# First MLP layer of a hybrid attention and RWKV block: four half-block units replaced by two nested seven-product levels

### Which function is being tuned?

```python
def _layer(x, shift_row, wkv0, attend, p):
    ...
    merged = (jax.nn.sigmoid(gate_a) * (att @ p['w_branch_a'])
              + jax.nn.sigmoid(gate_b) * (rwkv_y @ p['w_branch_b']))
    x = x + merged @ p['w_out']
    hm = _rmsnorm(x, p['norm_mlp'])
    x = x + jnp.square(jax.nn.relu(hm @ p['w_mlp_in'])) @ p['w_mlp_out']
    return x, k, v, k_idx, wkv_new, h[:, -1]
```

### What was edited?

The first layer of a round no longer runs as four units. Its 1,024 by 1,024 weights are cut into quarters of 512 by 512, combined by the outer seven-product scheme, and each outer product is done by an inner seven-product scheme: 49 products, each of four matmuls (128x128 by 128x272) into two PSUM banks. Before, a round's first layer was 56 pieces of the same size. The second layer keeps its units.

- Weights: ScalarE multiplies the quarters by the norm's gain (the activations are no longer scaled). VectorE makes four outer sums of 128x2048, and four inner sums of 128x512 for each of the seven outer products.
- Right sides: in round 0 VectorE makes 28 inner blocks of 128x544 from the outer sums, in a ring of nine slots. They and the 21 blocks that need no inner sum are stored to DRAM. Rounds 1 to 3 read all 49 back through the ring.
- Results: each product is one tile of 128x544, eight of a round copied by ScalarE, 41 added by VectorE. One outer product is kept whole and added into two quarters later.
- Relu and token factor stay on VectorE, over whole quarters; the square moves to ScalarE. The squares of x are added on GpSimd.
- The instruction streams of each engine are merged in the order of modelled times (the numbers behind `yield`), from a step of 1.83 and a unit of 25.6.

```diff
+class Quarters:
+    ORDER = ("P1", "P6", "P7", "P4", "P5", "P2", "P3")
+    STEPS = ("P1", "P2", "P5", "P6", "P3", "P7", "P4")
+    RAW = ("P1", "P2", "P3")
+    COPIED, FIRST, OPENS = ("P1", "P5"), ("P1", "P5", "P6", "P4"), ("P1", "P2", "P5")
+    BEFORE = {"P2": "P1", "P3": "P6", "P7": "P5"}
+    AFTER = {"P1": "P2", "P6": "P3", "P5": "P7"}
+    SEQ = [(0, "P1"), (0, "P2"), (0, "P5")]
+    for q in range(7):
+        SEQ += [(q, "P6")] + [(q + 1, "P1")] * (q < 6) + [(q, "P3"), (q, "P7")]
+        SEQ += [(q + 1, "P2"), (q + 1, "P5")] * (q < 6) + [(q, "P4")]
+    TURNED = [n for n, (_, step) in enumerate(SEQ) if step not in ("P1", "P2", "P3")]
+    ACTS, DVES = [], []
+    for q, step in SEQ:
+        (ACTS if ORDER[q] in ("P1", "P5") and step in ("P1", "P5", "P6", "P4") else DVES).append((q, step))
+    RING = 9
...
+    def banks(self, q, step):
+        if step == "P2":
+            return 2, 3
+        if step in ("P5", "P3"):
+            return 4, 5
+        return (0, 1) if q % 2 else (6, 7)
...
+    left = {"P1": quarter["a11"], "P6": s2, "P7": quarter["a21"], "P4": quarter["a22"], "P5": s1, "P2": quarter["a12"], "P3": s4}
+    inner = [t.rearrange("p (n k c) -> p n k c", n=4, k=2) for t in (d.w[:, 0, :], d.s[:, 0:2048])]
+    x_right = {"P1": x1[:, 0:4, LO], "P2": x1[:, 4:8, LO], "P3": x1[:, 4:8, HI], "P5": tm[:, 0, :, :], "P6": tm[:, 1, :, :],
+               "P7": whole, "P4": tm[:, 2, :, :]}
...
+            def store_blocks():
+                for b, n in enumerate(f.TURNED):
+                    yield at(0, n) - 9.0
+                    sp.wait_ge(x_turned, b + 1)
+                    sp.dma_start(p.right_d[n], ring[b % f.RING]).then_inc(moved[b % f.RING], 16)
...
+            def load_blocks():
+                T = len(f.TURNED)
+                for b in range(T, T + 49 * (R - 1)):
+                    r, q, step = f.product_of(b)
+                    br, bq, bstep = f.product_of(b - f.RING)
+                    yield max(at(br, f.nth(bq, bstep) + 1) + 0.2, at(0, 49))
+                    if b == T:
+                        sp.wait_ge(x_raw, 16 * 21)
+                        for s in range(f.RING):
+                            sp.wait_ge(moved[s], 16 * len(range(s, T, f.RING)))
+                    sp.wait_ge(*f.product(br, bq, bstep))
+                    sp.dma_start(ring[b % f.RING], p.right_d[f.nth(q, step)].rearrange("p (k t) -> p k t", k=2))\
+                        .then_inc(moved[b % f.RING], 16)
...
+            for n in range(4 * H2):
+                pool.wait_ge(squared, n + 1)
+                if n >= 2:
+                    pool.wait_ge(sq_added, n - 1)
+                t = (LO, HI)[n % 2]
+                G.tensor_tensor(rs[:, t], rs[:, t], squares[:, n % 2, :], ALU.add).then_inc(sq_added, 1)
...
+            def product(r, q, step):
+                base, e = left[f.ORDER[q]], inner[q % 2]
+                was = ML + r * H2 - 1
+                if step == "P1":
+                    ready(pe, r, q)
+                if step == "P5":
+                    pe.wait_ge(e_summed, 7 * r + q + 1)
+                if step == "P2":
+                    if q:
+                        pe.wait_ge(*f.kept(r, q - 1, "P2"))
+                        if r == 0 and q in (3, 4):
+                            pe.wait_ge(rooted, q - 1)
+                    else:
+                        pe.wait_ge(*d.nth_kept(was, "P2", 1))
+                elif step == "P5":
+                    if q:
+                        pe.wait_ge(*f.kept(r, q - 1, "P3"))
+                    else:
+                        pe.wait_ge(*d.nth_kept(was, "P3", 1))
+                elif step == "P1":
+                    if q >= 2:
+                        pe.wait_ge(*f.kept(r, q - 2, "P4"))
+                    elif q:
+                        pe.wait_ge(*d.nth_kept(was, "P4", 1))
+                    elif r:
+                        pe.wait_ge(*f.kept(r - 1, 6, "P4"))
+                else:
+                    pe.wait_ge(*f.kept(r, q, {"P6": "P1", "P7": "P6", "P4": "P7", "P3": "P5"}[step]))
...
+                for m, bank in enumerate(f.banks(q, step)):
+                    for k in range(2):
+                        c = slice(128 * m, 128 * m + 128)
+                        if step in sums:
+                            w = e[:, sums[step], k, c]
+                        else:
+                            lam, bet = {"P1": (0, 0), "P2": (1, 0), "P4": (1, 1)}[step]
+                            w = base[:, 2 * lam + k, 256 * bet + 128 * m:256 * bet + 128 * m + 128]
+                        ins = nc.tensor.matmul(ps[:, bank, 0:272], w, right[:, k, :], start=(k == 0 and step in f.OPENS),
+                                               stop=(k == 1), skip_group_check=True)
+                ins.then_inc(f.made, 1)
...
             for r in range(R):
+                for q, step in f.SEQ:
+                    product(r, q, step)
+                    if r == 0 and q in (2, 3) and step == "P6":
+                        norm_sums(q)
                 def hidden_ready(step, k):
-                    if step in ("P1", "P2") and k == H2 - 1:
-                        pe.wait_ge(h_ready, 2 * H2 * (r + 1) - (step == "P1"))
-
+                    if k == 0 and step in ("P1", "P2", "P3"):
+                        pe.wait_ge(h_squared, 5 * r + 3)
+                    if k in (0, 2) and step in ("P5", "P6", "P7", "P4"):
+                        pe.wait_ge(h_summed, 8 * r + {"P5": (1, 3), "P6": (2, 4), "P7": (5, 6), "P4": (7, 8)}[step][k // 2])
+                opened = {step: (f.kept(r, q, last),) * 2 for step, q, last in (("P1", 5, "P4"), ("P2", 6, "P2"), ("P5", 6, "P3"))}
                 for j in range(H2):
-                    d.multiply(pe, ML + r * KO + j, x_right, x_ready if r == 0 and j == 0 else None)
-                for j in range(H2):
-                    d.multiply(pe, ML + r * KO + H2 + j, h_right, hidden_ready if j == 0 else None)
+                    d.multiply(pe, ML + r * H2 + j, h_right, hidden_ready if j == 0 else None, opened if j == 0 else None)
...
+            def scale_weights():
+                for r in range(R):
+                    for n, q in (("a11", 0), ("a21", 2), ("a22", 3), ("a12", 5)):
+                        yield at(r - 1, f.nth(q, "P4") + 8) if r else -80.0
+                        if r == 0:
+                            act.wait_ge(g_in, 16)
+                        act.wait_ge(q_in[n], 16 * r + 16)
+                        k0 = 4 * corner[n][0]
+                        for k in range(H2):
+                            nc.scalar.mul(quarter[n][:, k, :], quarter[n][:, k, :], g[:, k0 + k:k0 + k + 1])\
+                                .then_inc(q_scaled[n], 1)
+            def keep():
+                for r in range(R):
+                    for q, step in f.ACTS:
+                        yield at(r, f.nth(q, step) + 1) + 0.1
+                        act.wait_ge(*f.product(r, q, step))
+                        if r == 0 and q == 4:
+                            act.wait_ge(x_raw, 16 * 21)
+                        nc.scalar.copy(f.part(target[f.ORDER[q]], step), f.pair(ps, q, step)).then_inc(f.by_act, 1)
+            def square_hidden():
+                for r in range(R):
+                    for n, part in enumerate((c21, c22, c11, c12[:, 0:2, :], c12[:, 2:4, :])):
+                        yield finished(r, n) + 0.2
+                        act.wait_ge(h_scaled, 5 * r + n + 1)
+                        nc.scalar.activation(part, part, ACT.Square).then_inc(h_squared, 1)
+            weave(scale_weights(), squares_of_x(), roots(), keep(), square_hidden())
...
-            def scaled_square(a, t):
-                ch.done(V.scalar_tensor_tensor(out=a, in0=a, scalar=0.0, in1=rs[:, t], op0=ALU.max, op1=ALU.mult))
-                return V.tensor_tensor(a, a, a, ALU.mult)
-
-            for r in range(R):
...
+            def x_blocks():
+                for b, n in enumerate(f.TURNED):
+                    q, step = f.SEQ[n]
+                    yield at(0, n) - 10.0
+                    if q == 0:
+                        dve.wait_ge(*d.nth_kept(OUT + 3, "P2", 1))
+                    else:
+                        dve.wait_ge(x_summed, 4 if q == 1 else 5 if q == 2 else 6)
+                    if b >= f.RING:
+                        dve.wait_ge(*f.product(*f.product_of(b - f.RING)))
+                        dve.wait_ge(moved[b % f.RING], f.moved(b - f.RING))
+                    base = x_right[f.ORDER[q]]
+                    b11, b12, b21, b22 = (f.part(base, s) for s in ("P1", "P6", "P4", "P5"))
+                    to = ring[b % f.RING]
+                    if step in ("P6", "P4"):
+                        other = f.block(0, f.nth(q, {"P6": "P5", "P4": "P6"}[step]))
+                        dve.wait_ge(x_turned, other + 1)
+                    u, v = {"P5": (b12, b11), "P7": (b22, b12), "P6": (b22, None), "P4": (b21, None)}[step]
```

(195 more changed lines are left out.)

253 lines of the change are left out of this document (153 added, 100 removed).

### What did one profiled run look like?

The page is one execution under the profiler, slowest core; times in us unless marked ns, Lnnn a source line. Parts: engine busy times, 40 slices in busy tenths (PEclk is TensorE's granted clock), DMA queues, the critical chain, the costliest instruction groups (busy, mean ns, idle before and its releaser), DMA issues. The chain is left out here.

```text
span 2540.7 us, 48505 instructions
## 1 busy us (share of the span) xinstructions
PE 2382.3 (94%) x19725; PEld 1788.4 (70%) x19725; DVE 1388.6 (55%) x3025; ACT 761.7 (30%) x1434; POOL 64.5 (3%) x102
## 2 busy tenths in 40 slices
PE   6999999999898989888899889999999999999998
PEld 4566788765656566655566577788888888888886
DVE  3257888964555655246665657555434534534433
ACT  4235888333243432225555511121001000000101
POOL 0020000000000000001110100000000000000000
PEclk8989999999999989899999999999999999999999
DMA  6441222352232313248887563211111111111112
GB/s 183 117 116 61 85 79 86 120 158 84 60 105 56 82 51 93 81 120 253 265 279 250 189 210 110 77 34 50 34 45 39 37 47 34 50 34 50 34 34 79
DMA packets 289401, 252.14 MB, mean 99 GB/s; under 512 B 53606, under 2 KB 240583, under 8 KB 289052
## 3 DMA queue, kind: packets, MB, share of 16 engines
q1 hardware_dynamic: 214068, 198.18, 25.0%
q10 hardware_dynamic: 75112, 50.87, 7.1%
HBM read 198.84 MB, written 48.59 MB: 97 GB/s over the span
## 5 line engine op out<-in xcount | busy, mean ns | idle before, releaser
L2957 DVE TENSOR_TENSOR x<-x,ps_mm 128x272 f32<-128x272 f32 x280 | 120.8, 435 | 308.2 <-PE ps_mm L2924 308.0
L1286 PE MATMUL rwkv_banks<-gate_sides_then_att_T 128*128 128x384 f32 (+1 forms) x768 | 280.0, 497 | 7.8 <-PEq L441 3.7
L2948 ACT COPY merged_then_hidden<-ps_mm 128x272 f32<-128x272 f32 x160 | 61.7, 386 | 719.5 <-PE ps_mm L2924 719.5
L2924 PE MATMUL ps_mm<-merged_then_hidden,w_mm 128*128 128x272 f32 x960 | 227.1, 393 | 1.6 <-DVE sums_of_right_sides_ L3177 0.9
L2924 PEld LDWEIGHTS ps_mm<-merged_then_hidden,w_mm 128*128 128x128 f32 x960 | 182.2, 190 | 39.9 <-DVE sums_of_right_sides_ L3177 1.3
L2924 PE MATMUL ps_mm<-v_T_and_gates_then_h_mlp,w_mm 128*128 128x272 f32 x864 | 204.5, 392 | 0.0
L1286 PEld LDWEIGHTS rwkv_banks<-gate_sides_then_att_T 128*128 128x128 f32 x768 | 139.3, 197 | 75.6 <-issue 17.7
L2924 PEld LDWEIGHTS ps_mm<-v_T_and_gates_then_h_mlp,w_mm 128*128 128x128 f32 x864 | 164.1, 190 | 33.9
L2924 PE MATMUL ps_mm<-sums_of_right_sides_,w_sums_mm 128*128 128x272 f32 x704 | 165.3, 392 | 0.9 <-DVE sums_of_right_sides_ L3135 0.9
L2957 DVE TENSOR_TENSOR merged_then_hidden<-merged_then_hidden,ps_mm 128x272 f32<-128x272 f32 x120 | 51.5, 434 | 195.4 <-PE ps_mm L2924 195.4
L2924 PEld LDWEIGHTS ps_mm<-sums_of_right_sides_,w_sums_mm 128*128 128x128 f32 x704 | 133.7, 190 | 28.8 <-issue 1.3
(11 more groups left out here) (507 smaller groups left out, 4044.4 us busy)
## 6 DMA issues: line engine op xcount, KB each, us to landing
v_pages<-in_cache_v SPq DMA_DIRECT2D x128, 256.0 KB, 5.1
gate_sides_then_att_T<-in_w_in ACTq DMA_DIRECT2D x46, 512.0 KB, 4.2
_and_tildes_then_k_pages<-in_cache_k SPq DMA_DIRECT2D x88, 256.0 KB, 3.3
w_mm<-in_w_mlp_in SPq DMA_DIRECT2D x32, 512.0 KB, 4.9
w_mm<-in_w_mlp_out SPq DMA_DIRECT2D x32, 512.0 KB, 5.1
w_pr<-in_w_in SPq DMA_DIRECT2D x27, 512.0 KB, 5.3
k_pages<-in_cache_k SPq DMA_DIRECT2D x40, 256.0 KB, 3.3
v_T_and_gates_then_h_mlp<-gates_T SPq DMA_DIRECT2D x16, 544.0 KB, 4.7
```

The source lines that it names most:

```text
L1286: ins = MM(B[:, gate_bank(n), 0:w], gw[:, n % 2, k_, :], hc[:, k_, 0:w], start=(k_ == 0), stop=(k_ == KO - 1))
L2924: ins = self.nc.tensor.matmul(self.ps[:, c, self.BANK[step], 0:272], left[step][:, k, :], right[step][:, k, 272 * c:272 * c + 272], start= ...
L2948: self.nc.scalar.copy(self.target(step, rows, c), self.out(act, u, step, c)).then_inc(self.by_act, 1)
L2957: self.nc.vector.tensor_tensor(to, to, ps, ALU.add).then_inc(self.by_dve, 1)
```

### What were the times without the change?

| | before |
|---|---|
| median of 3 runs | 2540.11 us (2534.7 to 2543.07) |
| span of the profiled execution | 2540.7 us |
| TensorE matmul busy | 2382.3 us (94%) |
| TensorE weight load busy (overlaps) | 1788.4 us (70%) |
| VectorE busy | 1388.6 us (55%) |
| ScalarE busy | 761.7 us (30%) |
| GpSimd busy | 64.5 us (3%) |
| DMA | 252.14 MB, mean 99 GB/s |

### What was expected?

The prediction took TensorE to bound the kernel where the change acts: 2540 - 51 (fewer pieces) + 15 (stalls, rounds 1 to 3) + 12 (round 0) = 2516 us, with 2494 to 2543 us in 8 of 10 cases.

### Faster or slower?

Slower: a run takes 1.1% more time than it did.

The changed kernel takes 2566.05 us (median of 4 runs, 2559.99 to 2575.39) against 2540.64 us for the kernel before (4 runs, 2534.7 to 2543.07). The ratio is 1.0109, with a 95% interval of 1.0079 to 1.0139: slower by 1.1%.

A forecast was written before the change was run, and what follows sets the result against it.

The forecast's parts named there:

- The saving on TensorE, 51 us: First layer of each of four rounds: 49 pieces instead of 56, at 1.83 us each, take 51 us off the path.
- The read-back of the right blocks: Block reads of the 49 products: some 71 GB/s added to 42, nine slots giving 16 us of lead, no wait expected.
- What VectorE gives back, 15 us in rounds 1 to 3 and 12 us in round 0: TensorE stalls behind VectorE's in-order queue: 15 us for rounds 1 to 3, 12 us for round 0 with its extra work.
- a thin, even loss of 5 us a round: Rounds 1 to 3: 3 us a round in the first layer plus 2 us at the change to the second.
- some 80 us of VectorE's work inside the 90 us of the 49 products: First layer of a round: about 87 us of VectorE work, some 80 of them during the 90 us of products.
- two products lie between an add and the product that waits for it: PSUM banks in the first layer: a product waits for the one before in its bank, two products, 3.7 us, between.
- The strongest way to slower: VectorE falls behind every round, each outer product costs TensorE 2.5 us: 70 us given back, 2559 us; slower overall 0.12.

### Why was the prediction wrong?

It forecast 2516 us, faster by 1%; the kernel took 2566.05, slower by 1.1% (ratio 1.0109, 1.0079 to 1.0139).

- **The saving on TensorE, 51 us: right.** A product takes 1.83 us, and 7 fewer a round for four rounds are 51.3 us. With VectorE's work on whole quarters (the adds of the shared product, relu, hidden sums, inner weight sums) cut to 8 columns, and every matmul and the read-back kept, the kernel took 2515.55 us for 2540.31 before. In the traces its MLP was 31.6 us shorter than before, with 20 us of waits and slow matmuls still in it.
- **The read-back of the right blocks costs nothing: right.** TensorE waited for no DMA in the MLP; data moved at 97 GB/s for 41 before.
- **What VectorE gives back, 15 us in rounds 1 to 3 and 12 us in round 0: the step that failed.** 78 us were given back: about 33 us in round 0 and the unit ahead of it, and about 45 us in the other three. The mechanism was named (an add late in an in-order queue stops TensorE), but it was priced as a thin, even loss of 5 us a round from an engine near 90% busy. The prediction put some 80 us of VectorE's work inside the 90 us of the 49 products; VectorE was busy for 68.5 of 105.2 us in the first layer of round 1, 65%, and in the first 60 us of that layer TensorE did not wait at all. The loss sits at two places of a round, and average load does not say where.
- **Main cause: the add that frees the bank for a round's last product stood behind work that no product waited for.** It came 6 us late: four weight sums of the second layer, a relu, two hidden sums and a wait for ScalarE were ahead of it. That, with the slow matmuls behind, cost 38 us in four rounds. Moving the hidden sums behind the add, by 0.04 in a modelled time, took 17 us off (2548.92 us); moving the weight sums too took 22 us off in all (2544.37 us). The prediction's assumption that two products lie between an add and the product that waits for it does not hold there: there is no further outer product to interleave, and the last two products, P7 and P4 of the seventh outer product, are neighbours.
- **Second cause: too much VectorE work around the seventh outer product.** Two adds and a relu of 2.4 us each delay its inner sums; TensorE waits 3.5 us (4.8 in round 0), 23 us in all with the slow matmuls. Moving these sums ahead of the two adds and the relu returned 7 us (2558.75 us), as the wait went to the next adds; in the kernel with the whole-quarter work cut to 8 columns it vanished.
- **A cost that was left out: the clock.** Behind the waits of 6.9 us the granted clock was 0.50 and the next product took 3.5 to 3.8 us, and so it was behind three of the four waits of 3.5 to 4.8 us. About 20 of the 78 us are this; without them the kernel would still be slower, by 78 - 20 - 51 = 7 us.
- **A cost that was left out: GpSimd.** Sums of 128x512 on VectorE took 1.82 us beside GpSimd's adds and 0.69 without; with those adds one column wide the kernel took 2553.53 us, and the two waits behind such sums cost 7.5 us less.
- **The strongest way to slower** was put at 2559 us by a wait of 2.5 us in each of 28 outer products. The time was near (7 us off), the shape was not: the first five outer products of rounds 1 to 3 cost next to nothing and the last two 14 to 17 us.

All three moves together (the hidden sums, the second layer's weight sums and the seventh inner sums), with the same 527 us of VectorE work as the changed kernel, gave 2538.91 us, ratio 0.9977 to the kernel before (0.9951 to 1.0003). So order accounts for 27 us of the loss, the whole of the measured slowdown. What is left between it and the 51 us hoped for was not taken apart: the kernel with thin whole-quarter work took 23 us less again (2515.55 us), but in the old order, and the two were not tried together, nor a longer tail of interleaved products.

### What carries over to other kernels?

Where an engine's queue is merged by modelled times, look at the end of each round by itself: interleaving runs out there, and an add with one product of slack needs to be ahead of everything that nobody waits for yet. Price a seven-product scheme by the waits at such places, read from the order of the queue, and not by mean load. Where TensorE waits for 2 us or more, count up to 3 us of slow matmuls behind the wait: it was so behind most such waits here, and not behind all.

### What did the runs show of the hardware?

- The lower clock after short waits varied: behind waits of 3.1 us, with the hidden sums moved, the next product took 1.9 us in two rounds and 3.4 and 3.6 us in the others; behind 3.5 us it was slow in two rounds of three; behind 6.9 us it was slow in all four (3.5 to 3.8 us). It can follow waits of 2.2 us too: with all three moves made, the product behind that wait took 2.4 to 3.1 us in three of three rounds, at a granted clock of 0.61 to 0.73; with the inner sums alone moved, behind the same wait, it was slow in one round of three. So single traces of kernels with the same waits differ by a few us from this alone.
- GpSimd's adds and VectorE's weight sums slowed each other. A GpSimd add of 128x544 took 1.3 us where VectorE was idle or added out of PSUM, and 1.8 to 2.2 beside VectorE's sums of two SBUF tiles; VectorE's 128x512 sum went from 0.69 to 1.82 us. The Trainium skill, "SBUF — State Buffer", section "SBUF: two separate sides", says that the two share a port pair as an exclusive lock, which a VectorE instruction with two SBUF inputs needs as well, so that the loser waits for the other's whole instruction. By that rule a sum may cost its own time and one add of GpSimd's; the trace is near it, with 1.82 us against 0.69 + 1.3 = 2.0.
- Adds of 128x544 out of PSUM that follow one another start every 0.64 us, though each is shown with 0.72.
